# The prompt's attention set between projection jobs, and MLP turns one piece later

**Trace summary.** The page is one execution under the profiler, slowest core; times in us unless marked ns, Lnnn a source line. Parts: engine busy times, 40 slices in busy tenths (PEclk is TensorE's granted clock), DMA queues, the critical chain, the costliest instruction groups (busy, mean ns, idle before and its releaser), DMA issues. The chain is left out here.

```text
span 3355.8 us, 50172 instructions
## 1 busy us (share of the span) xinstructions
PE 3160.8 (94%) x19554; PEld 2837.4 (85%) x19554; DVE 1310.9 (39%) x2230; ACT 1528.0 (46%) x3048; POOL 1496.0 (45%) x848
## 2 busy tenths in 40 slices
PE   4999999988899999999979999999799999999998
PEld 2999898767799989989969998987678999999997
DVE  3164377755621231141133435776654113113112
ACT  4223366544644444454442234655555444444443
POOL 1352101136755565565544420011476556556554
PEclk6999999999999999999989999999899999999999
DMA  5223502675444444444431353036554444445443
GB/s 191 76 73 107 143 17 84 205 256 163 157 125 126 144 133 126 145 132 126 146 104 40 92 130 98 17 131 207 167 172 133 126 145 146 127 126 158 131 126 113
DMA packets 359691, 433.36 MB, mean 129 GB/s; under 512 B 35512, under 2 KB 291272, under 8 KB 358944
## 3 DMA queue, kind: packets, MB, share of 16 engines
q1 hardware_dynamic: 359312, 430.01, 41.7%
q10 hardware_dynamic: 144, 0.13, 0.0%
HBM read 375.50 MB, written 54.58 MB: 128 GB/s over the span
## 5 line engine op out<-in xcount | busy, mean ns | idle before, releaser
L2417 POOL TENSOR_TENSOR w_lo<-w_raw,w_hi 128x1024 fp32r<-128x1024 f32 x432 | 1055.3, 2443 | 728.9 <-ACT w_hi L2337 728.9
L2337 ACT CAST w_hi<-w_raw 128x1024 fp32r<-128x1024 f32 x432 | 453.1, 1049 | 930.7 <-PE ps L2287 543.2
L2447 DVE TENSOR_TENSOR u_lo<-mix,u_hi 128x384 fp32r<-128x384 f32 x192 | 265.2, 1381 | 1208.0 <-ACT u_hi L2348 1208.0
L2285 PE MATMUL ps<-h_hi,w_hi 128*128 128x384 f32 x1536 | 519.8, 338 | 2.5 <-ACT mix L2344 2.5
L2287 PE MATMUL ps<-h_hi,w_lo 128*128 128x384 f32 x1536 | 519.1, 338 | 0.0
L2286 PE MATMUL ps<-h_lo,w_hi 128*128 128x384 f32 x1536 | 518.3, 337 | 0.0
L2302 PE MATMUL ps<-w_hi,u_hi 128*128 128x512 f32 x1152 | 457.0, 397 | 0.0
L2304 PE MATMUL ps<-w_hi,u_lo 128*128 128x512 f32 x1152 | 456.2, 396 | 0.0
L2303 PE MATMUL ps<-w_lo,u_hi 128*128 128x512 f32 x1152 | 455.3, 395 | 0.0
L1301 PE MATMUL ps<-h_hi,p_w_hi 128*128 128x384 f32 x960 | 331.2, 345 | 21.7 <-POOL p_w_lo L1539 21.7
L1302 PE MATMUL ps<-h_lo,p_w_hi 128*128 128x384 f32 x960 | 324.3, 338 | 0.0
(11 more groups left out here) (278 smaller groups left out, 5106.6 us busy)
## 6 DMA issues: line engine op xcount, KB each, us to landing
w_raw<-in_w_ffn_up SPq DMA_DIRECT2D x192, 512.0 KB, 4.2
w_raw<-in_w_ffn_down SPq DMA_DIRECT2D x192, 512.0 KB, 3.3
ring<-in_w_ada SPq DMA_DIRECT2D x80, 512.0 KB, 5.3
w_raw<-in_w_in SPq DMA_DIRECT2D x34, 512.0 KB, 4.2
out_y_sample<-x SPq DMA_DIRECT2D x32, 512.0 KB, 2.9
w_raw<-in_w_out SPq DMA_DIRECT2D x30, 512.0 KB, 3.4
x<-out_y_sample SPq DMA_DIRECT2D x24, 512.0 KB, 5.0
w_raw<-in_w_out SPq DMA_DIRECT2D x36, 256.0 KB, 4.5
```

What stands on the lines that cost most here:

```text
L2285: pe.matmul(ps[:, 6, 0:CW], wh[:, k, :], hi[:, k, cc], start=(k == 0), stop=False)
L2337: act.copy(w_hi[:, i % 3, :], raw[:, i % 3, :]).then_inc(sem("piece_hi"), 1)
L2417: pool.tensor_tensor(w_lo[:, i % 3, :], raw[:, i % 3, :], w_hi[:, i % 3, :].bitcast(F32), ALU.subtract).then_inc(sem("piece_lo"), 1)
L2447: dve.tensor_tensor(u_lo[:, j % 2, m, :], square[:, i % 2, :], u_hi[:, j % 2, m, :].bitcast(F32), ALU.subtract).then_inc(sem("m_u_lo"), 1)
```

**Timings so far.**

| | before |
|---|---|
| device time, median of 3 runs | 3357.39 us (3357.09 to 3363.11) |
| profiled execution: time / span | 3357.55 us / 3355.8 us |
| TensorE (PE) busy | 3160.8 us, 94% |
| ScalarE (ACT), GpSimd (POOL), VectorE (DVE) busy | 46%, 45%, 39% |
| mean granted TensorE clock | 0.97 |
| one pair of latent units, first scores to first scores (407.04 to 413.61 us) | 6.57 us |
| spacing of 128x384 matmuls in a job (24 in a job or an up piece) | 0.17 us |

**Task.**

```python
def gqa_attention(q, k, v):            # 6 query heads, 2 key heads, head width 64
    ...
        s = jnp.einsum('bqngd,bsnd->bngqs', qblk, k, preferred_element_type=jnp.float32) * scale
        p = jax.nn.softmax(s, axis=-1).astype(v.dtype)
        return jnp.einsum('bngqs,bsnd->bqngd', p, v)

def context_mixer(...):                # the prompt reads only its own 128 keys
    out_a = gqa_attention(qa, ka, va)

def latent_mixer(...):                 # latents read 1024 latent and 128 cached context keys
    out_a = gqa_attention(qa, jnp.concatenate([ka, ck_a.astype(ka.dtype)], axis=1),
                          jnp.concatenate([split_heads(va, KV_ATTN), cv_a.astype(va.dtype)], axis=1))

def trunk_layer(x, mods, mixer, g_pre_mix, g_post_mix, g_pre_ffn, g_post_ffn, w_up, w_down):
    sh1, sc1, gt1, sh2, sc2, gt2 = mods
    mix_out, extras = mixer(rms_norm(x, g_pre_mix) * (1 + sc1) + sh1)
    x = x + gt1 * rms_norm(mix_out, g_post_mix)
    h = rms_norm(x, g_pre_ffn) * (1 + sc2) + sh2
    x = x + gt2 * rms_norm(squared_relu_mlp(h, w_up, w_down), g_post_ffn)
    return x, extras
```

**Change tried.** The prompt's units leave the pair loop of mixer A. Their scores, the turn of their probabilities and their product with the values are issued behind projection jobs 59, 61 and 63, in PSUM banks 6 and 7; a GpSimd copy puts the output in place, and the clearing of half of the low keys moves up to an earlier piece. The four query tiles that were turned in the prompt's pairs are now turned at the ends of latent pairs 1 to 4, and split ahead of the copies of the next pair's turned probabilities. In the tail, turns of groups 0, 2, 3 and 4 move one piece later, except the third of group 0.

```diff
-                def q_turned(i):
-                    return ps[:, (2, 4)[(i - n_turned) % 2], 0:3 * P].rearrange("p (m n) -> p m n", m=3)
-
-                def turned_in(p):
-                    return [i for i in (n_turned + 2 * p, n_turned + 2 * p + 1) if i < NT]
+                def q_turned(p):
+                    return ps[:, 6 + (p + 1) % 2, 0:3 * P].rearrange("p (m n) -> p m n", m=3)
+
+                def turned_after(p):
+                    return n_turned + p - 1 if p >= 1 and n_turned + p - 1 < NT else None
...
                 def S(i, a, b):
-                    at = i % 2 * 1536
-                    if units[i]["n"] == P:
-                        at = (1, 5)[i % 2] * 512
+                    at = (1 - i % 2) * 1536
                     return psf[:, at + a:at + b]
...
                         turn(2 * p + 1)
                         for i in (2 * p + 2, 2 * p + 3):
                             if i < nu:
                                 scores(i)
-                        for i in turned_in(p):
-                            turn_queries(i)
                         if p == 0:
                             pe.wait_ge(sem("a_q_low"), n_turned)
+                        elif turned_after(p - 1):
+                            pe.wait_ge(sem("a_q_low"), turned_after(p - 1) + 1)
                         apply(p)
+                        if turned_after(p):
+                            turn_queries(p, turned_after(p))
 
                 def copy_groups(eng, e, i):
...
+                        if turned_after(p - 1):
+                            i = turned_after(p - 1)
+                            act.wait_ge(sem("a_q_turned"), i + 1)
+                            high_parts(act, q_turned(p - 1), q=queries(i)).then_inc(sem("a_q_high"), 1)
...
                             if i < nu:
                                 exp(i)
-                        for i in turned_in(p):
-                            act.wait_ge(sem("a_q_turned"), i + 1)
-                            high_parts(act, q_turned(i), q=queries(i)).then_inc(sem("a_q_high"), 1)
...
                     for p in range(nu // 2):
+                        if turned_after(p - 1):
+                            i = turned_after(p - 1)
+                            dve.wait_ge(sem("a_q_high"), i + 1)
+                            low_parts(dve, q_turned(p - 1), q=queries(i)).then_inc(sem("a_q_low"), 1)
...
+                AT_PROMPT_SCORES, AT_PROMPT_TURN, AT_PROMPT_APPLY = 59, 61, 63
                 AT_QUERIES = (57, len(jobs) - 3, len(jobs) - 3, len(jobs) - 2, len(jobs) - 1)
...
                     for i, t in enumerate(TILES):
+                        if t == PROMPT:
+                            continue
                         for g_, n in ((g_, n) for g_ in range(3) for n in range(2)):
...
+
+                            def prompt_scores():
+                                pe.wait_ge(sem("a_low_cleared"), 1)
+                                pe.wait_ge(sem("a_keys_low"), 4)
+                                pe.wait_ge(sem("a_q_low"), 1)
+                                for u, (g_, n) in enumerate(PROMPT_UNITS):
+                                    q_, k_ = queries(0)[:, n, g_, :], slice(PROMPT * P, (PROMPT + 1) * P)
+                                    pe.matmul(prompt_S(u), q_, a_KH[:, n, k_], start=True, stop=False)
+                                    mm = pe.matmul(prompt_S(u), q_, a_KL[:, n, k_], start=False, stop=True)
+                                mm.then_inc(sem("prompt_scores_ready"), 1)
+
+                            def prompt_turn():
+                                pe.wait_ge(sem("prompt_exp_done"), 1)
+                                for u in range(6):
+                                    mm = pe.transpose(prompt_S(u), prompt_P[:, u, :], ident[:, :])
+                                mm.then_inc(sem("prompt_probs_turned"), 1)
+
+                            def prompt_apply():
+                                pe.wait_ge(sem("prompt_probsT_copied_act"), 1)
+                                pe.wait_ge(sem("prompt_probsT_copied_dve"), 1)
+                                pe.wait_ge(sem("prompt_rden_spread"), 1)
+                                for u, (g_, n) in enumerate(PROMPT_UNITS):
+                                    pe.matmul(prompt_bank(0)[half(n), g_, :], a_V[:, PROMPT, half(n)], prompt_PT[:, u, :], start=True, stop=True)
+                                for g_ in range(3):
+                                    mm = pe.transpose(prompt_bank(1)[:, g_, :], prompt_spread[:, g_, :, :].rearrange("p j d -> p (j d)"), ident[:, :])
+                                mm.then_inc(sem("prompt_applied"), 1)
 
                             for q, (kind, p, n) in enumerate(jobs):
                                 if kind == "gates":
...
                                     turn_columns()
+                                if q == AT_PROMPT_SCORES:
+                                    prompt_scores()
+                                elif q == AT_PROMPT_TURN:
+                                    prompt_turn()
+                                elif q == AT_PROMPT_APPLY:
+                                    prompt_apply()
...
+                                if q == AT_PROMPT_SCORES:
+                                    act.wait_ge(sem("prompt_max_ready"), 1)
+                                    act.wait_ge(sem("b_columns_copied"), 1)
+                                    for u in range(6):
+                                        a = act.activation(prompt_P[:, u, :], prompt_S(u), ACT.Exp, bias=prompt_nmax[:, u:u + 1],
+                                                           accum_out=prompt_den[:, u:u + 1])
+                                    a.then_inc(sem("prompt_exp_done"), 1)
+                                elif q == AT_PROMPT_TURN:
+                                    act.wait_ge(sem("prompt_probs_turned"), 1)
+                                    act.copy(prompt_PT[:, 0:3, :], prompt_bank(0)).then_inc(sem("prompt_probsT_copied_act"), 1)
+                                elif q == AT_PROMPT_APPLY:
+                                    act.wait_ge(sem("prompt_applied"), 1)
+                                    act.copy(prompt_rden_T, prompt_bank(1)).then_inc(sem("prompt_rden_copied"), 1)
                                 if q == AT_LOG:
...
                                 piece_low(p)
+                                if p == NA + NB + 4:
+                                    pool.wait_ge(sem("piece_lo"), p + 1)
+                                    pool.wait_ge(sem("a_rotated"), NT)
+                                    clear_low(pool, a_KL)
...
+                                if q == AT_PROMPT_SCORES:
+                                    dve.wait_ge(sem("prompt_scores_ready"), 1)
+                                    for b in range(2):
+                                        a = dve.tensor_reduce(prompt_nmax[:, 3 * b:3 * b + 3], prompt_bank(b), AX.X, ALU.max, negate=True)
+                                    a.then_inc(sem("prompt_max_ready"), 1)
+                                elif q == AT_PROMPT_TURN:
+                                    dve.wait_ge(sem("prompt_exp_done"), 1)
+                                    dve_step(dve.reciprocal(prompt_rden, prompt_den))
+                                    dve.tensor_copy(prompt_spread.rearrange("p g j d -> p (g j) d"), prompt_rden.unsqueeze(2).to_broadcast([P, 6, HD])).then_inc(sem("prompt_rden_spread"), 1)
+                                    dve.wait_ge(sem("prompt_probs_turned"), 1)
+                                    dve.tensor_copy(prompt_PT[:, 3:6, :], prompt_bank(1)).then_inc(sem("prompt_probsT_copied_dve"), 1)
+                                elif q == AT_PROMPT_APPLY:
+                                    dve.wait_ge(sem("prompt_rden_copied"), 1)
+                                    dve.tensor_tensor(prompt_out, prompt_bank(0), prompt_rden_T, ALU.mult).then_inc(sem("prompt_out_done"), 1)
...
                     e, j = u // 3, u % 3
-                    return BEGIN[e] + 3 + 2 * j, BEGIN[e] + (3 if e == 0 else 4) + 2 * j
+                    at = BEGIN[e] + ((4, 6, 7), (3, 5, 7), (4, 6, 8), (4, 6, 8), (4, 6, 8), (3, 5, 7))[e][j]
+                    return at, at if e == 0 else at + 1
 
```

More of the change, by code:

```diff
@@ L714, in S, with turn_queries @@
                 def S(i, a, b):
-                    at = i % 2 * 1536
-                    if units[i]["n"] == P:
-                        at = (1, 5)[i % 2] * 512
+                    at = (1 - i % 2) * 1536
                     return psf[:, at + a:at + b]
                 def PTp(i, k, z):
-                    at = (i % 2 * 3 + k // 3) * 512 + k % 3 * P
+                    at = ((1 - i % 2) * 3 + k // 3) * 512 + k % 3 * P
                     return psf[:, at:at + (z - k) * P]
                 def out_p(p):
-                    return ps[:, 6 + p % 2, p % 2 * 2 * P:p % 2 * 2 * P + P]
+                    return ps[:, 6 + p % 2, 0:P]
                 def rden_p(p):
```

(68 more changed lines are left out.)

**Predicted.** The prediction took the kernel to be bound by TensorE (94% busy). From 3357.4 us it took 19 for the tail and 8 for the attention (net 4 a layer), giving 3330 us, between 3316 and 3344.

**After the run.** Faster: a run takes 0.8% less time than it did.

The changed kernel takes 3331.75 us (3330.81 to 3334.07, four runs) where the kernel before takes 3358.14 us: a ratio of 0.992, interval 0.9902 to 0.9937. It is faster by about 26 us.

A forecast was written before the change was run, and what follows sets the result against it.

The forecast's parts named there:

- The tail's term: MLP and output projection: of 38.6 us waiting for normed tiles, the 19.2 us at the moved turns all go.
- The attention's gain: Start of mixer A: 15.1 us of prompt units go, about 3 us of products stay; about 12 us gained a layer.
- the prompt's stretch of 15.1 us: Mixer A before: the prompt's six units keep TensorE from 384.15 to 399.23 us, mostly waiting.
- What is given back: First latent pairs: four query-tile splits ahead of the copies lengthen each pair by up to 2 us, 8 us a layer.

**Why the prediction was right.**

**The main cause.** The kernel is about 26 us faster mainly because the tail's turns moved one piece later: with that alone the kernel before took 3341.11 us beside 3361.25 us, 20 us less; with the attention's part alone it took 3352.64 us, 8.6 us less. The forecast was 3330 us from 19 and 8 us; 3331.75 us were measured.

**The tail's term, forecast at 19.2 us, came out at 20 us, but not as argued.** The forecast took all the waits in the moved groups and nothing else. Those waits did go: TensorE's waits for normed tiles fell from 38.6 to 20.5 us. Two things that it left out nearly cancel, and that is luck. First, not all idle time went. The stall had given ScalarE, VectorE and GpSimd time to catch up; now TensorE runs into waits for them further on. Timeline of the changed kernel behind the group at the start of the MLP, where the wait was 3.77 us before:

```profile
900.81 0.41 PE L2367 MATMUL ps<-h_hi,w_hi 128*128 128x384 f32 x1 [1.42 <-ACT mix L2426]
...
906.28 0.63 PE L2330 MATMUL ps<-ident_sb,y 128*128 128x128 f32 x4 [1.06 <-DVE h_full L2557]
```

An up piece waits 1.42 us for ScalarE's relu, and the second half of the turn 1.06 us for VectorE's modulation. Over the whole trace, waits for modulated tiles came up at 4.3 us and those for the relu rose by 2.8 us; with the later turns alone both are there as well. The waits for normed tiles fell by 18.1 us and not by 19.2, because those of the middle third of the output projection, whose turns did not move, grew by 1.1. So the idle time behind the moved turns fell by about 11 us (18.1 - 4.3 - 2.8) rather than 19.

Second, the waits had cost more than themselves. Stretches of the kernel before and then of the changed kernel, around that wait and at the same pieces (us, then busy time and instructions of PE, PEld, DVE, ACT, POOL; the granted clock is the third number from the end):

```profile
900.00:910.00 10.00, 7.30 (x25) 5.97 (x26) 9.53 (x11) 4.73 (x9) 6.70 (x6) 0.66 0.48 172
```

```profile
896.00:906.00 10.00, 7.80 (x41) 6.68 (x39) 9.15 (x10) 6.43 (x10) 7.35 (x7) 1.00 0.50 174
```

Behind the 3.77 us wait the clock stood at its lower level for part of the stretch (1.2 of 2.4 GHz; 0.66 is the mean of the stretch), and 25 matmuls fill 7.30 busy us; in the changed kernel it stays at 1.00, and 41 fill 7.80. The Trainium skill ("TensorE: Matmul & The Clock Gate", Part 1) has the clock fall when TensorE has been idle and rise with activity; this trace agrees, with 0.66 around the wait and 1.00 without it. Over both tails, TensorE's busy time confirms the sum. The kernel before and then the changed one, from the first output-projection matmul to the next layer's first job, and to the last up matmul:

```profile
760.33:1739.61 979.28, 936.38 (x4622) 831.90 (x4621) 294.37 (x274) 463.36 (x698) 578.71 (x289) 0.98 0.44 135
2405.47:3330.47 925.00, 911.91 (x4511) 811.21 (x4510) 251.24 (x210) 423.13 (x621) 560.35 (x263) 0.99 0.45 139
```

```profile
758.48:1723.57 965.09, 930.13 (x4623) 825.79 (x4621) 307.77 (x274) 463.81 (x698) 580.64 (x289) 0.98 0.44 137
2384.53:3303.67 919.14, 909.50 (x4511) 809.40 (x4510) 264.86 (x210) 423.06 (x621) 562.30 (x263) 1.00 0.45 140
```

Of the 20.1 us, 8.7 are busy time (1848.3 to 1839.6 us for the same work) and 11.4 idle time. How much of the 8.7 us is this change's own stays uncertain: with the old turn steps and only the attention changed, the tail of layer 0 was also 4.4 us shorter in the one trace of it, with its idle time as before (42.9 and 43.0 us).

**The attention's gain, forecast at about 12 us a layer, came out at 12.0 us** from each layer's first job to the first turn of latent probabilities. The prompt's products lengthened the jobs by 3.3 us (3 forecast) and waited for nothing. One reading was off without harm: the prompt's stretch of 15.1 us in the kernel before was called mostly waiting, but TensorE was busy for 8.59 us of it, at a mean clock of 0.66. With what is given back, projection and mixer A took 4.6 and 4.0 us less in the two layers, where 4 was forecast.

**What is given back, forecast at up to 8 us a layer, was 7.8 us**: four pairs of 8.52 us in place of 6.57. The reason given was that the pairs that also split a query tile into high and low parts do it ahead of the copies that the next scores wait for. That was too narrow. With the split moved behind the copies the pair still took 8.39 us and the kernel 3333.93 us; with ScalarE's and VectorE's split left out and the turns kept, the pair took 6.93 us and the kernel 3317.76 us beside 3361.20. The three turns cost their own 0.36 us on an engine that was already full. The loop from copies to scores, maximum, exponential and turn has too little slack beyond TensorE's work in a pair for the split: two instructions on ScalarE followed by two on VectorE, 2.1 us in a row, lengthen it by about 1.6 us in one order and 1.5 us in the other.

**Left out: 2.2 us lost in layer 0** between the start of the neighbourhood stage and the output projection. One place where TensorE waits longer is a VectorE copy that meets GpSimd. The two in that stage, in the changed kernel, and then before:

```profile
569.23 2.90 POOL L411 TENSOR_TENSOR c_second_set<-c_second_set,rows_at_lo 128x1280 f32<-128x1280 f32 x1
...
569.24 2.98 DVE L1013 COPY rows_at_lo<-small 128x128 f32<-128x128 f32 x1
```

```profile
573.27 3.00 POOL L411 TENSOR_TENSOR c_second_set<-c_second_set,rows_at_lo 128x1280 f32<-128x1280 f32 x1
...
573.27 0.23 DVE L1012 COPY rows_at_lo<-small 128x128 f32<-128x128 f32 x1
```

The same copy of 128 columns takes 2.98 us in place of 0.23: here it begins 0.01 us behind a GpSimd addition and ends with it (572.2 us), and TensorE waits 1.69 us for it; in the kernel before the two began together, and the copy was done at once. The Trainium skill ("SBUF — State Buffer", Who interferes with whom) says that some VectorE instructions and GpSimd share a pair of ports, and that the second to come waits for the whole instruction of the first; the row agrees.

That this wait makes the loss is not shown, nor that the loss belongs to the change. With the later turns alone, the attention as before, the same copy took 0.72 us and TensorE shows no wait for it, yet the stage took 198.7 us, against 196.6 us before and 198.8 us in the changed kernel. And in layer 1 the kernel before has such a copy too (2.93 us, with a wait of 1.7 us).

**What to carry to other kernels.**

Where one engine is nearly always busy, a wait on it can have two prices, its length and a slower clock behind it, and it has a worth, the time in which the other engines catch up. Moving the consumer one piece later took 18 us off one kind of wait, brought 7 us of others, and came with about 9 us less matmul time: look for the next wait in line before counting the whole.

Work taken out of one pipeline's start must not land in its loop. In a loop whose chain through the other engines is nearly as long as the busy engine's work, 0.36 us of added matmuls cost just that, but 2.1 us of work in a row on two other engines cost 1.5 to 1.6 us each time, in either order.

**What was not expected of the hardware.**

A wait of 2.8 us on TensorE was followed by the full clock in the kernel before (1.00, 30 matmuls in the next 6 us) and by the lower one in the changed kernel with the first group's turns put back (0.59, 17 matmuls), at the same place in the program. The same holds for a wait of 3.2 us in the MLP: 0.83 and 47 matmuls in the 10 us behind it in one run, 1.00 and 56 in another. The price of a short wait is therefore not fixed: the same tail of layer 0 took 4.4 us more in one trace than in another, with equal idle time.

A VectorE copy of 128x128 numbers took 0.23 us or 2.98 us, depending on whether it began together with a GpSimd addition or 0.01 us behind its start. In the traces of all runs, 45 such copies began after the start of an addition of this stage and more than 0.06 us ahead of its end: each ended 0.08 to 0.09 us after the addition.
